# A denser side chain in the first expert tile, and a dense product that begins 28 calls before the second tile

### What is the reference?

```python
def one(xt):                                  # a tile of 128 tokens, D_MODEL = 1024
    q = (xt @ w_query).reshape(blk, PEER_HEADS, 2, D_KEY // 2)
    s = jnp.einsum('thcd,cnd->thcn', q, sub_keys).astype(jnp.float32)
    ...                                       # top 16 of 16 x 16 sums, for each head
    g = jax.nn.softmax(sc, axis=-1)
    u = expert_u[idx]                         # 128 experts for each token
    act = jax.nn.gelu(jnp.einsum('thkd,td->thk', u, xt).astype(jnp.float32), approximate=False)
    vv = expert_v[idx]
    return jnp.einsum('thk,thkd->td', (g * act).astype(vv.dtype), vv)
```

### What was edited?

The projection runs four matmuls a step in place of three, and the pauses of the three engines' chains shrink so that a tile takes ten steps in place of twelve. The dense product begins 28 steps before tile 1 in place of 14. Its burst falls from three to two matmuls at every fourth step in place of every eighth, as well as at every second step of the scoring as before. The loads of the first three u blocks move from behind the chain's stores to the point where the last projection has ended, and the load of the parked tokens (`mT4`) moves ahead of two other loads on the same queue. The computation is the same.

```diff
     BURST = 3
-    LEAD = 14
+    CHAIN_BURST = 4
+    LEAD = 28
...
                 if a == LAST - 1:
+                    sp.wait_ge(projected, 2 * LAST)
+                    for b in range(3):
+                        block_load(sp, b)
+                if a == LAST - 1:
                     sp.wait_ge(m_turned, LAST - 1)
...
-                yield from out_project(pe, a, BURST)
+                yield from out_project(pe, a, CHAIN_BURST)
...
-                yield from pause(8)
+                yield from pause(6)
                 square_scalar(act, a)
...
-                yield from pause(4)
+                yield from pause(3)
                 add_vector(dve, a, 0)
-                yield from pause(3)
+                yield from pause(2)
                 add_vector(dve, a, 1)
...
-            yield from pause(4 if k == 1 else 50 if k < FULL else 26)
+            yield from pause(20 if k == 1 else 50 if k < FULL else 26)
...
-            return BURST - 1 if scoring or at % 8 == 1 else BURST
+            return BURST - 1 if scoring or at % 4 == 1 else BURST
...
                 ahead_sync(sp)
+                sp.wait_ge(mT_parked, 16 * (LAST - 2))
+                sp.dma_start(mT4.rearrange("p c q -> p (c q)"), t["park_mT"]).then_inc(mT_in, 16)
                 rows_load(sp, 1)
                 tokens_load(sp, 2)
-                sp.wait_ge(mT_parked, 16 * (LAST - 2))
-                sp.wait_ge(projected, 2 * LAST)
-                sp.dma_start(mT4.rearrange("p c q -> p (c q)"), t["park_mT"]).then_inc(mT_in, 16)
-                for b in range(3):
-                    block_load(sp, b)
```

### What does the profiler show before the change?

How to read it: one execution, slowest core, us unless ns; L and a number is a source line. 1 busy time by engine, 2 the same in 40 slices (tenths; PEclk the granted TensorE clock), 3 DMA queues, 4 the chain that set the end, 5 groups by cost and what they waited for, 6 DMA issues and landing times. The chain is left out here.

```text
span 3365.8 us, 35716 instructions
## 1 busy us (share of the span) xinstructions
PE 2855.7 (85%) x11604; PEld 1081.7 (32%) x11604; DVE 1712.2 (51%) x4812; ACT 879.4 (26%) x2506; POOL 1198.8 (36%) x1243
## 2 busy tenths in 40 slices
PE   8999976868668669999999999999966677757995
PEld 3455533335222223333333333333311110102332
DVE  4335435543768735664456644575346373632334
ACT  2232214433343322224222242223300000012224
POOL 0000003310233333333333333333356666655552
PEclk9999987989779779999999999999988795957997
DMA  3399829965899999999999999999999999999997
GB/s 108 101 341 322 284 81 350 337 221 203 331 364 377 394 388 413 421 420 421 410 420 421 421 421 417 421 418 421 422 379 418 418 416 408 413 411 360 417 404 317
DMA packets 294500, 1214.07 MB, mean 361 GB/s; under 512 B 33893, under 2 KB 73530, under 8 KB 224338
## 3 DMA queue, kind: packets, MB, share of 16 engines
q0 software_dynamic: 165008, 917.14, 67.0%
q1 hardware_dynamic: 124010, 286.33, 23.3%
q10 hardware_dynamic: 5296, 8.32, 0.7%
HBM read 1150.20 MB, written 133.10 MB: 381 GB/s over the span
## 5 line engine op out<-in xcount | busy, mean ns | idle before, releaser
L3046 DVE CUSTOM_DVE_ANT_0 ex_ring<-ex_ring,ex_rows 128x1024 f32<-128x1024 f32 x544 | 664.7, 1224 | 625.9 <-DMA ex_ring<-in_expert_uv,ex_idx_cur 594.2
L2931 POOL DMA_INDIRECT ex_ring<-in_expert_uv,ex_idx_cur x512 | 574.2, 1121 | 1130.9 <-PE ex_acc L3120 953.6
L2183 PE MATMUL ex_pt<-ex_wo 128*128 128x512 f32 x2048 | 924.4, 599 | 19.2 <-DMA ex_wo<-in_uT 19.2
L3120 PE MATMUL ex_acc<-ex_ring,ex_diag 128*32 128x512 f32 x4096 | 633.5, 699 | 241.0 <-DVE ex_diag L3053 173.3
L2935 POOL DMA_INDIRECT ex_ring<-mid_expert_vh,ex_idx_cur x512 | 490.6, 958 | 311.3 <-PE ex_acc L3120 194.8
L2183 PEld LDWEIGHTS ex_pt<-ex_wo 128*128 128x128 f32 x2048 | 381.8, 190 | 547.7 <-issue 524.5
L3053 DVE SCALAR_TENSOR_TENSOR ex_diag<-ex_ring,ex_gate_cur,ex_pick_row 128x32 f32<-128x32 f32 x512 | 127.6, 252 | 444.0 <-DMA ex_ring<-mid_expert_vh,ex_idx_cur 368.6
L3120 PEld LDWEIGHTS ex_acc<-ex_ring,ex_diag 128*32 128x32 f32 x4096 | 88.6, 115 | 708.0 <-DVE ex_diag L3053 389.1
L2973 ACT ACTIVATE ex_act_out<-ex_dots 128x2 f32<-128x2 f32 x272 | 54.9, 202 | 711.1 <-DVE ex_dots L3046 710.6
L349 PE MATMUL pj_bank<-pj_aT,pj_wbuf 128*128 128x512 f32 x512 | 228.9, 602 | 5.1 <-DVE pj_aT L546 5.1
L2202 ACT ACTIVATE ex_wo<-ex_pt 128x512 f32<-128x512 f32 x128 | 76.2, 595 | 402.3 <-PE ex_pt L2183 257.4
(11 more groups left out here) (450 smaller groups left out, 2757.6 us busy)
## 6 DMA issues: line engine op xcount, KB each, us to landing
mid_expert_vh<-in_expert_uv SPq DMA_DIRECT2D x32, 2048.0 KB
ex_wo<-in_uT SPq DMA_DIRECT2D x128, 512.0 KB, 11.4
mid_expert_vh<-ex_wo SPq DMA_DIRECT2D x128, 256.0 KB, 14.9
at_ring<-in_cache_kT SPq DMA_DIRECT2D x64, 256.0 KB, 7.8
at_ring<-in_cache_kT POOLq DMA_DIRECT2D x64, 256.0 KB, 6.1
at_ring<-in_cache_v SPq DMA_DIRECT2D x64, 256.0 KB, 8.3
at_ring<-in_cache_v POOLq DMA_DIRECT2D x64, 256.0 KB, 6.1
pj_wbuf<-in_w_in SPq DMA_DIRECT2D x6, 2048.0 KB, 18.3
```

Source lines behind the costliest of these rows:

```text
L2183: mm = pe.matmul(pt[b % 2][:], block_buf[b % 3][:, c, :], mT4[:, c, :], start=(c == 0), stop=(c == KT - 1))
L2931: pool.indirect_dma_start(ring_flat[:, at:at + 2 * D], None, t["expert_uv"], index).then_inc(came[slot], 16)
L3046: dve.tensor_tensor_reduce(out=u, in0=u, in1=rows[:, j, :], scale=1.0, scalar=0.0, op0=ALU.mult, op1=ALU.add, accum_out=dots[:, f % HALVES ...
L3120: mm = pe.matmul(acc[n][quarter(j), :], diag[:, q % HALVES, p, :], value_row(c)[:, n * 512:(n + 1) * 512], start=False, stop=last <= 2, ti ...
```

### What were the times without the change?

| what | before |
| --- | --- |
| time, median of 3 runs | 3371.13 us (3367.47 to 3373.22) |
| profiled execution: time, span | 3367.8 us, 3365.8 us |
| TensorE matmul busy | 2855.7 us (85%) |
| VectorE / ScalarE / GpSimd busy | 1712.2 us / 879.4 us / 1198.8 us |
| DMA | 1214.07 MB, mean 361 GB/s |
| gathers of tiles 0 to 3, first and last start | 825.5 us, 2449.7 us |

### What was predicted before the run?

The prediction took DMA bytes as the limit in tiles 1 to 3, TensorE close behind: 9.8 us gained there, a third given back in tile 0, so 3371 - 6.5 = 3364.5 us, range 3353 to 3379.

### Faster or slower?

Slower: a run takes 0.93% more time than it did.

The changed kernel took 3402.29 us (3397.15 to 3406.91), the kernel before 3373.22 us in the same runs: a ratio of 1.0093 (95% interval 1.0074 to 1.0112). It is slower by about 29 us. The profiled execution took 3405.72 us, its span is 3403.7 us.

What follows compares the result with a forecast made beforehand.

Steps and rivals of the forecast that it cites:

- Tiles 1 to 3 are bound by the DMA, and 42 matmuls less there, 4.13 MB, are worth 9.8 us: Tiles 1 to 3: bytes limit, TensorE close behind; 5.25 blocks leave, saving 9.8 us at 421 GB/s.
- Only a third of that is given back in tile 0: Last 28 calls of tile 0: the moved 4.13 MB cost a third of 9.8 us, leaving about 6.5 us net.
- room in tile 0: Tile 0: spare DMA time earlier, at a share of 0.86, and at the tile's end, at 0.92.
- The shorter chain pulls its own loads and stores into idle time and so costs nothing: Tile 0: chain traffic moves into the earlier room, so part of the moved bytes lands in lost time; no separate size.
- Four matmuls a call may hold TensorE up, 17 us in tile 0: Tile 0: four projection matmuls and loads with two calls less to land delay in-order TensorE; 17 us over seven chain tiles.
- the strongest way to the other side: Tile 0: TensorE held up, 17 us lost against 9.8 us gained, giving 3379 us; slower by over 0.2% had chance 0.20.
- 2.5 us a tile: Tile 0: assumed loss for each of the seven chain tiles if TensorE is held up, 17 us together.
- the ring is refilled later: Tile 0: with TensorE held up, GpSimd refills the ring later; part of the 17 us case.

### Why was the prediction wrong?

The forecast was 3364.5 us, a gain of about 6.5 us; the kernel took 3402.29 us, 29 us more than before. The main cause lies in tile 0, which went from 421.1 to 455.0 us. The denser chain alone, with the dense product left where it was, makes tile 0 439.0 us long (+17.9) and the kernel 18.6 us slower; the dense product's earlier start with its lighter bursts and moved loads adds 16.0 us to tile 0 and takes back only about 11 us in tiles 1 to 3. With three matmuls a step and ten steps the same dense part adds 13.0 us to tile 0 (444.6 us in place of 431.6).

- *Tiles 1 to 3 are bound by the DMA, and 42 matmuls less there, 4.13 MB, are worth 9.8 us.* Right: those tiles took 1192.4 us in place of 1203.1, 10.7 us less, both times at 419 GB/s. (The trace counts 47.5 matmuls less there, 42.5 that went into tile 0 and five that went behind call 511.) TensorE's busy time fell by 34 us there and did not set the pace: it had shown 1196.5 of 1203 us as busy while the DMA limited. The Trainium skill ("Perfetto Trace Analysis", the note at its beginning) calls matmul busy time a bad metric of how near a kernel is to its limit; this trace agrees. In "DMA: Bandwidth & Descriptors" (section Specifications) it gives 435 GB/s as the ceiling of the ports and about 358 GB/s as one core's share of the memory; the 419 GB/s that one core alone held here for 1200 us is near the first and above the second, so for this case the measurement decides.

- *Only a third of that is given back in tile 0.* This step failed, as the term was mis-sized: I gave 3.3 us, and the moved dense product cost tile 0 16.0 us. I read room in tile 0 from a DMA share below 1. But the moved matmuls can only run after the chain. The room at the tile's end was a hole, in which TensorE stood 16.4 us for the dense product's first u block and the DMA share was 0.75 for 20 us; the shorter chain removes it by itself, since with nothing else moved the last 24 calls of tile 0 ran at 420 GB/s and a share of 1.01. So bytes that are put there find no idle time. With the dense product moved there, 5.3 of the 16.0 us lie before call 104 and 10.7 us in the last 24 calls, which ran at 395 GB/s with TensorE standing 7.9 us before its first dense matmul. By the estimate of 9.8 us for 4.13 MB the bytes account for more than half of the 16.0 us. The rest may lie in that wait: of eight kernels the two in which TensorE does not wait there ran those 24 calls at 416 and 420 GB/s, the six in which it waits 6.6 to 19.3 us at 361 to 402 GB/s. No run shows its price by itself.

- *The shorter chain pulls its own loads and stores into idle time and so costs nothing.* This is the step that failed most. I took the chain for a load that can be packed tighter. In its 330 us the DMA went from 364 to 329 GB/s, and to 331 GB/s with the denser chain alone, as fewer gathers passed beside it (91 in place of 101): a tile of the chain took 34.7 us where it had taken 36.9, with ten calls beside it and not twelve. By the end of the chain 9 us were won and 14 calls left over. With the denser chain alone call 104 starts 24.7 us later, and the last 24 calls win only 6.8 us back.

- *Four matmuls a call may hold TensorE up, 17 us in tile 0.* I had this as the strongest way to the other side, at 3379 us, and gave slower a chance of only 0.20. Its size was right, in part by luck, as its 2.5 us a tile came from no row: four matmuls a step, with twelve steps kept, lengthen tile 0 by 17.2 us and the kernel from 3369.55 to 3387.17 us. The way is not that the projection takes longer. The seven projections take 115 us in place of 124, but a pair of calls less passes beside each; the pair moves into the gaps behind, in which TensorE waits for other engines, and the gaps grow from 168 to 191 us. That the ring is refilled later fits: VectorE waits 49.5 us for gathers where it waited 27.1. The 3379 us fell short because they kept the 9.8 us as a net gain and had nothing for the dense product in tile 0. Two matmuls a step change nothing (ratio 0.9995, 0.9979 to 1.0011). Ten steps at three a step cost 10.5 us of tile 0 by themselves; the two do not add, since together they cost 17.9, and why is open.

- *What I had not counted:* the dense product ends later against tile 3. GpSimd's first gather of tile 4 waits 16.7 us for a store of the dense product in place of 11.0; the part behind tile 3 is 4.6 us longer.

The sum by parts, in the profiled executions: +17.9 (chain) + 16.0 (dense product in tile 0) - 10.7 (tiles 1 to 3) + 4.6 (behind) = 27.8 us, against 29.1 us between the medians. The chain's part is shown by the kernel that holds it alone; the dense product's part is the difference to it, as the kernel that was to hold the dense product alone lost 20.0 us behind tile 3, because its bursts left four dense matmuls over at the end of that tile. That the gaps grow because ring slots come free later, so that gathers start late, is read from VectorE's waits for gathers, the timeline and the DMA rate (344 GB/s with four a step, 364 before) and was not isolated by a run of its own. The earlier loads and the lighter bursts were not run apart from the earlier start.

### What carries over to other kernels?

A side chain that is interleaved by call count has two currencies: its own time and the calls that pass beside it. Before packing it tighter, read from the trace how long one round takes and what a call costs inside and outside of it; here a pair of calls beside the projection cost about 1.3 us (8.8 us over seven pairs) and one in the gaps about 3.7 us (22.3 us over six), so taking calls away from the projection was a loss even where it ended sooner. When work is moved between two stages, look for room in the stage as it will be after the other parts of the change, not as it was, and ask what made the room: here it was one wait.

### What did the runs show of the hardware?

- The DMA rate for this mix (gathers of 8 KB rows, block loads and stores) was 419 to 420 GB/s over 1200 us at a share of 1.02 in all eight kernels, whether 1003 dense matmuls started beside it or 956.
- The time from the start to the first gather, over code that no kernel changed, lay between 825.5 and 835.6 us in eight profiled executions. So a difference of 10 us between two whole spans is not settled by one profile each. Tiles 1 to 3, between two marks, took from 1202.7 to 1203.8 us in the five kernels that leave them unchanged.
